# Regrouped score and output products and a shifted tile pair in a gated-attention block on eight cores

## The diff under test

Three things are changed.

1. In `STEPS`, `S` 1 is moved from between the two parts of `V` 0 to directly behind `S` 0, and `S` 3 directly behind `S` 2.
2. In `OG`, the four masked products are issued first and the eight state products after them. Since two heads share a bank, only the first masked product of a bank carries the start flag; the other masked product overwrites its own columns without it. The counts of `og_pe` stay behind heads 1 and 3 of the state products.
3. `gt_hi` and `gt_lo` move up by 448 bytes (112 floats). A room of 2,048 bytes is opened for this, so all tiles that come after, and those that share the region, move by 2,048 bytes in all and stay on multiples of 2,048.

```
-         ("S", 0), ("V", 0, 0, 2), ("S", 1), ("V", 0, 2, 4), ("S", 2), ("V", 1, 0, 2), ("S", 3), ("V", 1, 2, 4),
+         ("S", 0), ("S", 1), ("V", 0, 0, 2), ("V", 0, 2, 4), ("S", 2), ("S", 3), ("V", 1, 0, 2), ("V", 1, 2, 4),
...
+GT_ROOM, GT_OFF = 512, 112
...
+            sb("gt_off", [P, GT_OFF], F32, region)
             gt = [sb("gt_hi", [P, KB, GLA_HEADS * DK], F32R, region),
                   sb("gt_lo", [P, KB, GLA_HEADS * DK], F32R, region)]
+            sb("gt_end", [P, GT_ROOM - GT_OFF], F32, region)
...
+            sb("w_gt_off", [P, GT_ROOM], F32, region)
             w_gt = sb("w_gt", [P, RAWS_GT, PIECE], F32, region)
...
-                    for h in range(GLA_HEADS):
-                        o = ps[:, 2 + h // 2, h % 2 * DV:(h % 2 + 1) * DV]
-                        t_.matmul(o, masked[:, h], v_tok[:, h], start=True, stop=False, skip_group_check=True)
+                    out = [ps[:, 2 + h // 2, h % 2 * DV:(h % 2 + 1) * DV] for h in range(GLA_HEADS)]
+                    for h, o in enumerate(out):
+                        t_.matmul(o, masked[:, h], v_tok[:, h], start=h % 2 == 0, stop=False, skip_group_check=True)
+                    for h, o in enumerate(out):
                         for c in range(2):
```

More of the change, by code:

```diff
@@ L258, in program @@
         with ExitStack() as region:
-            sb("hold_gates", [P, 2 * KB * GLA_HEADS * DK + KB * P + 2 * 2 * P + 2 * KB * P], F32, region)
+            sb("hold_gates", [P, GT_ROOM + 2 * KB * GLA_HEADS * DK + KB * P + 2 * 2 * P + 2 * KB * P], F32, region)
             w_gates = sb("w_gates", [P, 3, PIECE], F32, region)
         with ExitStack() as region:
-            sb("hold_gt_q", [P, 2 * KB * GLA_HEADS * DK + KB * P + 2 * 2 * P], F32, region)
+            sb("hold_gt_q", [P, GT_ROOM + 2 * KB * GLA_HEADS * DK + KB * P + 2 * 2 * P], F32, region)
             qT_lo = sb("qT_lo", [P, KB, P], F32R, region)
@@ L273, in program @@
         with ExitStack() as region:
-            sb("hold_gt", [P, RAWS_GT, PIECE], F32, region)
+            sb("hold_gt", [P, GT_ROOM + RAWS_GT * PIECE], F32, region)
             out_tok = sb("out_tok", [P, D_MODEL], F32, region)
```

## The program it belongs to

```
hn = rmsnorm(h); q,k,v,g,a, sq,sk,sv, gate_a,gate_b = split(hn @ w_in)
# branch A: gated linear attention, chunks of 64, 4 heads, DK 128, DV 256
cum = cumsum(log_sigmoid(a @ w_alpha2 + b) / 16)          # within a chunk
q_dec = q*exp(cum); k_dec = k*exp(-cum)
o = tril(q_dec @ k_dec.T) @ v  +  q_dec @ state            # "masked" and "state" products
o = rmsnorm(o) * silu(g)
# branch B: 16 query heads, 4 key heads, width 64, window of three 64-chunks, ALiBi, sinks
p = softmax(rmsnorm(q) @ rmsnorm(k).T * hd**-0.5 - slope*dist, sink)
h += (sigmoid(gate_a)*(o @ w_bg) + sigmoid(gate_b)*((p @ v) @ w_bs)) @ w_out
h += relu(rmsnorm(h) @ w_up)**2 @ w_down
```

## Where the time went without the edit

| | |
|---|---|
| median of 3 runs | 345.38 us (345.24 to 345.59) |
| profiled execution | 345.37 us |
| span of its slowest core (core 6) | 343.6 us (all cores 342.2 to 343.6) |
| TensorE busy | 337.6 us, 98% of the span |
| VectorE, ScalarE busy | 279.0 us (81%), 247.0 us (72%) |
| DMA | 83.21 MB, mean 242 GB/s |
| granted TensorE clock | 1.00 on this core |

### One profiled run, no edit

The page is one execution under the profiler, slowest core; times in us unless marked ns, Lnnn a source line. Parts: engine busy times, 40 slices in busy tenths (PEclk is TensorE's granted clock), DMA queues, the critical chain, the costliest instruction groups (busy, mean ns, idle before and its releaser), DMA issues.

```text
span 343.6 us, 4440 instructions; the slowest of 8 cores (342.2 to 343.6 us)
## 1 busy us (share of the span) xinstructions
PE 337.6 (98%) x1624; PEld 273.2 (80%) x1624; DVE 279.0 (81%) x337; ACT 247.0 (72%) x335; POOL 1.0 (0%) x7
## 2 busy tenths in 40 slices
PE   8899999999999999999999999999999999999996
PEld 7577788888788888888887568787788888888885
DVE  2699699868986574558589966989999989998894
ACT  4796779757965454632959688877889888888880
POOL 0000000000000000000000000000000000000000
PEclk9999999999999999999999999999999999999999
DMA  7999433350998846659549999999999999999701
GB/s 188 296 282 259 147 122 126 122 171 17 274 319 282 249 157 197 178 186 292 191 125 284 325 340 327 341 324 326 318 332 332 336 286 340 336 328 320 249 2 61
DMA packets 23781, 83.21 MB, mean 242 GB/s; under 512 B 2768, under 2 KB 3152, under 8 KB 23760
## 3 DMA queue, kind: packets, MB, share of 16 engines
q1 hardware_dynamic: 22896, 81.47, 74.9%
q10 hardware_dynamic: 864, 1.46, 1.3%
HBM read 82.40 MB, written 0.52 MB: 241 GB/s over the span
## 4 chain that ended last, share of the span: by engine, by line
PE 86%; DVE 6%; DMA 3%; ACT 2%; issue 1%; SPq 1%; DVEq 0%
PE ps L1035 26%; PE ps L1037 25%; PE ps L1036 25%; DMA w_raw<-xt 3%; DVE w_lo L750 2%; PE ps L1314 1%; PE ps L1304 1%; PE ps L1337 1%; ACT xg_hi L536 1%; PE ps L1181 1%; PE ps L1285 1%; PE ps L1282 1%; PE ps L1138 1%; DVE t_e L833 1%; PE ps L1065 1%
## 5 line engine op out<-in xcount | busy, mean ns | idle before, releaser
L750 DVE TENSOR_TENSOR w_lo<-w_raw,w_hi 128x1024 fp32r<-128x1024 f32 (+1 forms) x63 | 73.7, 1207 | 7.0 <-ACT w_hi L512 7.0
L512 ACT ACTIVATE w_hi<-w_raw 128x1024 fp32r<-128x1024 f32 (+1 forms) x63 | 64.7, 1044 | 16.7 <-PE ps L1037 16.6
L512 ACT ACTIVATE w_hi<-w_more 128x1024 fp32r<-128x1024 f32 x41 | 43.0, 1059 | 7.8 <-PE ps L1037 7.6
L750 DVE TENSOR_TENSOR w_lo<-w_more,w_hi 128x1024 fp32r<-128x1024 f32 x41 | 48.5, 1218 | 0.1
L750 DVE TENSOR_TENSOR w_lo<-w_gt,w_hi 128x1024 fp32r<-128x1024 f32 x32 | 37.9, 1218 | 2.4 <-ACT w_hi L512 2.4
L1035 PE MATMUL ps<-w_hi,xo_hi 128*128 128x512 f32 x96 | 38.7, 403 | 0.0
L512 ACT ACTIVATE w_hi<-w_gt 128x1024 fp32r<-128x1024 f32 x32 | 33.4, 1060 | 6.1 <-PE ps L1037 5.9
L1036 PE MATMUL ps<-w_lo,xo_hi 128*128 128x512 f32 x96 | 37.5, 391 | 0.0
L1037 PE MATMUL ps<-w_hi,xo_lo 128*128 128x512 f32 x96 | 37.5, 390 | 0.0
L1035 PE MATMUL ps<-w_hi,act_h_hi 128*128 128x512 f32 x64 | 25.9, 405 | 0.0
L1035 PE MATMUL ps<-w_hi,act_u_hi 128*128 128x512 f32 (+1 forms) x68 | 25.8, 380 | 0.0
(11 more groups left out here) (225 smaller groups left out, 681.5 us busy)
## 6 DMA issues: line engine op xcount, KB each, us to landing
w_raw<-wt SPq DMA_DIRECT2D x57, 512.0 KB, 6.5
w_more<-wt SPq DMA_DIRECT2D x41, 512.0 KB, 18.4
w_gt<-wt SPq DMA_DIRECT2D x32, 512.0 KB, 16.5
w_gates<-wt SPq DMA_DIRECT2D x9, 512.0 KB, 4.9
w_raw<-xt SPq DMA_DIRECT2D x8, 512.0 KB, 8.9
w_raw<-xh SPq DMA_DIRECT2D x6, 448.0 KB, 6.3
w_gates<-xh SPq DMA_DIRECT2D x2, 448.0 KB, 8.4
w_raw<-wt SPq DMA_DIRECT2D x2, 256.0 KB, 6.7
```

The costliest lines, as they stand in the source:

```text
L512: a.activation(w_hi[:, m % SLOTS, 0:size], raw_piece(n, size), ACT.Copy).then_inc(hi_done, 1)
L750: v.tensor_tensor(w_lo[:, s, 0:size], raw_piece(w_at(m), size), w_hi[:, s, 0:size].bitcast(F32), ALU.subtract).then_inc(lo_done, 1)
```

## Expected

The prediction took the distances between TensorE's own starts as the bound from 35 us on. It summed 345.37 - 0.78 - 1.05 - 0 = 343.5 us, with range 343.1 to 343.9 (50%).

## On the chip

The edit hardly moved the run time (-0.49%).

Over the timed pairs of executions the changed kernel takes **0.9951** of the time before, 95% interval 0.9929 to 0.9973: of 345.4 us about 1.7 us, between 0.9 and 2.5. The forecast was 343.5 us, a saving of 1.9. Executions in which the cores of a die had a lower granted clock throughout are left out of every ratio here, and e8 is read on its cores 2 to 7 for that reason.

A forecast was written before the change was run, and what follows sets the result against it.

The forecast's parts named there:

- What bounds the kernel: From 35 us on: time is the sum of distances between TensorE's starts; other engines cause one wait of 0.2 us.
- Part 1: Score groups: each visit costs 0.39 us beyond its products; four visits become two, saving 0.78 us.
- The cover: Behind `S` 1: VectorE is done by 158.5, TensorE needs piece 40 at about 162.3, so 3.8 us to spare.
- Part 2: Output products in `OG`: grouping masked and state products takes 5.08 to 4.03 us, saving 1.05.
- the rival that they would not: `OG` groups don't close up: 0.35 lost there, 0.2 more at `S` 1 and `S` 3, total 344.1; 14%.
- the state cover: Before `OG`: VectorE ends the states 0.70 us before TensorE arrives; this moves with TensorE; if fixed, 0.08 is lost.
- Wherever the kind of product changes: TensorE's borders: the distance between starts is longer by about 0.1 us on either side of such a change.
- Part 3: G's place, 96 state products in `V`: the move to 448 bytes doesn't matter, taken as 0.
- The bound of 1.06: State products in `V`: 96 x 0.011 = 1.06 us is the most that G's new place can gain.
- if the spacing in `V` leaves 0.12 either way: Sign of a wrong forecast: state products in `V` no longer start 0.12 us apart.
- G's new place helps: Rival on state products in `V`: up to 1.06 us more gained, total 342.5, or 343.0 at the half; 20%.
- Kept to the end: Later stages: transfers and VectorE, idle 0.94 us before the merge, don't absorb the gain; nothing else is fixed in time.

The follow-up runs named there:

- e8: Changed kernel with `xo` at 448 bytes too, G kept at 448: `S` 0 to `KV` 31.054 us, squares to `QT` 80.85 instead of 80.63.
- e1: Kernel before with only the score steps regrouped, `OG` and G's place as before: `S` 0 to `KV` 31.674 us (before 32.453), `OG` 5.078.
- e2: Kernel before with only the masked products put ahead of the state products: `OG` 4.033 us (before 5.078), `S` 0 to `KV` 32.454.
- e9: Changed kernel with `KV` over all 128 rows, the added rows zeros: `KV` to `OG` 7.18 us instead of 7.54; ratio to the kernel before 0.9929.
- e3: Kernel before with only G's halves moved to 448 bytes: `S` 0 to `KV` 32.200 us (before 32.453), ratio 0.9986.
- e5: Changed kernel with G at 1,024 bytes instead of 448: `S` 0 to `KV` 31.667 us, `OG` 4.033.
- e11: Changed kernel with G at 256 bytes instead of 448: `S` 0 to `KV` 31.680 us, `OG` 4.033.
- e6: Changed kernel with G at 64 bytes instead of 448: `S` 0 to `KV` 31.507 us, `OG` 4.033.
- e4: Kernel before with `w_hi`, `w_lo`, `xo` and `gt` all moved by 448 bytes together: `S` 0 to `KV` 32.457 us, `OG` 5.078.
- e12: Changed kernel with `xo` at 448 bytes and G back on a multiple of 2,048: `S` 0 to `KV` 31.776 us, `OG` 4.038.
- e7: Changed kernel with the state products of `OG` ordered by chunk, all four heads of the first ahead of the second: `OG` 4.944 us.
- e10: Changed kernel run again with no edit: ratio 0.9936 to the kernel before, `S` 0 to `KV` 31.387 us, `OG` 4.033.

## Looking back

### Why the prediction was right, and where it was not

**What bounds the kernel.** It held: TensorE's starts from 35 us on are the time, and what two stretches lost no other gave back.

**Part 1** said 0.78; e1 measured 0.779. The second pairs start without a wait. The low parts of pieces 40 and 41 are the record at 157.11 and the first of the two at 158.25, done at 158.33 and 159.46, so 7.7 after the first eviction, where the working had 7.8. The cover was larger than its 3.8: piece 40 is needed behind `S` 2 and `S` 3, which the working left out, at 164.83 on this core, 6.5 after it is ready.

```profile
164.83 0.50 PE L1039 MATMUL ps<-w_hi,xo_hi 128*128 128x512 f32 x1
```

**Part 2** said 5.08 to 4.03, 1.05; e2 measured 5.078 to 4.033, 1.045. The group sizes agree too: masked 1.82 (1.71 + 0.09 + 0.02), state 1.88 (1.71 + 0.155 + 0.02). The side-by-side pairs close up, and the rival that they would not is out. So, for this kernel, is the rule that stood beside it from "TensorE: Matmul & The Clock Gate" of the Trainium skill, that a load overlaps a running matmul only in another row group: the eight records of the masked products use the same rows, each has a load of its own, and they start 0.215 apart (1.82 / 8 = 0.23 with the border out of them), as close as their streaming. On the state cover the forecast chose right as well: the chain moved with TensorE, and 0.70 stayed 0.69 to 0.70.

**Why there is a border** was put wrongly. "Wherever the kind of product changes" is not what e9 shows. The sum came out since every border that the change touches is also one into or out of products of 64 rows (the scores) or of 64 columns in both halves (the state products of `OG`). That no other sort of border was touched was luck; the sizes were read from those very borders. An account by type would have seen nothing to gain in e9. For the columns the cause is inferred and not tested.

**Part 3** is the term that was mis-sized: taken as 0, it is **-0.25** by itself (e3) and **-0.30** with the scores regrouped (e1 to the changed kernel). Of the 0.30, 0.135 lies between state products, 0.045 at the borders of their groups, and 0.12 between dense products in `V` and just behind it, which no reading of G's own slices would have found. The failed step is "the nearest rows say that the address doesn't matter". Those rows, G's slices and the tiles of `D`, all have stationary and streamed tiles on multiples of 256 bytes; e5 and e11 show that between such places there is indeed no difference (31.667 and 31.680 against 31.674), and e6 and e3 that there is one outside them. The rows could not say what was asked of them. The bound of 1.06 held, and of it a quarter came. By the forecast's own sign of being wrong, "if the spacing in `V` leaves 0.12 either way", it was wrong here: 0.120 became 0.118, and the rival "G's new place helps" is the one that happened, at a size too small for its range of totals. The sentence beside it drew from "SBUF — State Buffer" of the Trainium skill that the part is worth nothing; that no other engine holds TensorE up here agrees with the waits, but the step from there to the address is mine, and the measurement decides against it.

**Kept to the end** held in each point: the same wait of 0.2, the same 0.94 at the merge, no later stretch changed by more than 0.03.

**The total.** With Part 3 at its measured size the working gives 345.4 - 0.78 - 1.05 - 0.30 = 343.3; the ratios give 343.7 and 343.2. Both 343.5 and 343.3 lie inside both intervals, so the totals can't show the miss in Part 3; only the stretches do. The profiled execution took 344.17; the span of its core 7 is 1.3 over the dies' medians, and that core reaches its first score product 1.4 to 2.0 later than the others.

### What to carry to other kernels

Where TensorE is the bound and its waits are nil, list the distances between starts and put products whose borders cost time behind one another: here those of 64 rows, and those of 64 columns that use both halves. One visit cost 0.36 to 0.44 us. For `KV`, where nothing ran beside the half, filling the other half of the rows with zeros was cheaper than the visit. A price at an address that no row has is unknown, not zero: one run of that part alone costs little. And where a total can't resolve half a microsecond, the stretch between two fixed records, as median over the cores, repeats within 0.02 (31.374 and 31.387 for the same kernel).

### What the runs showed of the hardware that was not expected

- **Stationary and streamed tiles interact by their addresses.** By their medians state products start 0.120 us apart with G at a distance from `w_hi` and `w_lo` of a multiple of 256 bytes (before, e5, e11, e4), 0.117 to 0.118 with 448 or 64 bytes more, and 0.113 to 0.114 with `xo` moved too. Stretch A went from 31.67 down by 0.17 at 64 bytes and by 0.30 at 448; the state products gained the same in both, and the rest at 448 is in dense products whose tiles had not moved. Only one offset was tried between 0 and 256 and one above; the shape of the dependence is open, and so is its cause.
- **The same move can hurt.** With `xo` at 448 dense products went from 0.227 to 0.229 or more, in e8 and e12 alike.
- **A switch between 128 and 64 rows is paid on both sides, a change of type is not.** In by 0.09 and 0.10, out by 0.09 to 0.12 and 0.10 (around `S` 0 and 1), but 0 from float32r to float32 over the full array (`OG`'s entry, e9's entry), and 0 back again in the sum (e9's 1.96, the 0.89 around `KE`). Products of 64 columns in both halves pay alike (`OG`, `PV`); transposes that load 64 columns don't (`KE`).
- **Column halves overlap only with near neighbours.** With four products of one chunk ahead of four of the other, half of the overlap was left (2.79 us; in pairs 1.88).
- **The granted clock of single cores dips in the first 36 us.** Core 7 had a mean of 0.95 there in the profiled execution, and its span is 1.3 over the dies' medians. The mean hides one stretch at the lower level: from 16 to 19 us the granted clock was 0.56, and products of 512 columns started 0.43 apart instead of 0.23; from 12 to 15.5 us, before it, TensorE had been busy for 1.93 of 3.5 us. The same 0.95 in the first 36 us stands in e1, e3, e4, e5, e7, e9 and e12, on changing cores. It is not the only way to be late: in e10 core 1 starts its first score product at 150.28 with a granted clock of 1.00 throughout.
